# Attention products with the values as weights, and outputs and side parts alternating between two PSUM banks

### What is the reference?

```python
# mla, 6 heads (96-wide keys)
s = jnp.einsum('bqhd,bkhd->bhqk', qi, k) * scale
p = jax.nn.softmax(s, axis=-1)
o = jnp.einsum('bhqk,bkhe->bqhe', p, v)
# neighborhood ("na"), 6 heads: each token sees 8 x 16 neighbours, with a bias
p = jax.nn.softmax(s.reshape(...), axis=-1)
o = jnp.einsum('bhcrj,brcjhd->bchd', p, v_r)
# differential ("diff"), 4 heads: two softmaxes
a = p[:, :, 0] - lam * p[:, :, 1]
o = jnp.einsum('bhqk,bkhe->bqhe', a, v)
```

### What does the change do?

The products with the values swap operands: the weights are now the 64 columns of values and the 128 columns of probabilities stream. Even key blocks are summed in PSUM partitions 0 to 63, odd ones in 64 to 127, so the output is 64 by tokens, as two partial sums. Four query blocks fill a bank; banks 6 and 7 alternate, and side parts use the one that the outputs leave. ScalarE (na, mla) or VectorE (diff) copies each filled bank to SBUF, and TensorE multiplies it with two stacked 64x64 identities ("fold"), which adds the two halves and turns them back to tokens by 64; VectorE then divides half a head at a time. In each iteration the side part now comes after the product with the values. GpSimd's and VectorE's end of a head moves two or three iterations later.

```diff
@@ pe_weigh
-            if q == 0:
-                claim(6)
-                if kind == "mla":
-                    pe.wait_ge(*v_scaled.by(l, NT - 1))
+            if q == 0 and kind == "mla":
+                pe.wait_ge(*v_scaled.by(l, NT - 1))
+            if q % 4 == 0:
+                claim(out_bank(i))
             pe.wait_ge(*copied(l, i))
             for j in range(n):
-                last = mm(ps[:, 6, q * HV:(q + 1) * HV], turned_weights(i)[:, j * P:(j + 1) * P],
-                          v[:, t0 + j, hd * HV:(hd + 1) * HV], j == 0, j == n - 1)
+                last = mm(ps[64 * (j % 2):64 * (j % 2) + HV, out_bank(i), (q % 4) * P:(q % 4 + 1) * P],
+                          v[:, t0 + j, hd * HV:(hd + 1) * HV], turned_weights(i)[:, j * P:(j + 1) * P], j < 2, j >= n - 2)
             last.then_inc(*weighed.done(l, i))
-            if q == NT - 1:
-                bank_free[6] = o_moved.by(l, i // NT)
+            if q % 4 == 3:
+                bank_free[out_bank(i)] = out_copied(l, i // NT, q // 4)
...
+        def out_copy_waits(e, l, H, n):
+
+            e.wait_ge(*weighed.by(l, NT * H + 4 * n + 3))
+            if n or H:
+                e.wait_ge(*folded.by(l, H if n else H - 1, 1 - n))
+
+        def act_out_copy(l, H, n):
+            out_copy_waits(act, l, H, n)
+            fn(out_place(H)[:, :], ps[:, 6 + n, :], ACT.Copy).then_inc(*o_act.done(l, H, n))
+
+        def dve_out_copy(l, H, n):
+            out_copy_waits(dve, l, H, n)
+            dve.e.tensor_copy(out_place(H)[:, :], ps[:, 6 + n, :]).then_inc(*o_dve.done(l, H, n))
+
+        def pe_fold(l, H, n):
+            bank = put_side("fold", l, H, n)
+            if (H, n) == (0, 0):
+                pe.wait_ge(*consts_in.by("all"))
+            pe.wait_ge(*out_copied(l, H, n))
+            for c in range(4):
+                last = mm(ps[:, bank, c * HV:(c + 1) * HV], out_place(H)[:, c * P:(c + 1) * P], fold[:, :])
+            last.then_inc(*folded.done(l, H, n))
+            bank_free[bank] = o_moved.by(l, H, n)
...
+        side_bank, free_bank = {}, [7]
+
+        def out_bank(i):
+            return 6 + (i % NT // 4 if i >= 0 else 0)
+
+        def put_side(*part):
+            side_bank[part] = 6 if part[0] == "na" and part[2:] == (0, 0) else free_bank[0]
+            claim(side_bank[part])
+            return side_bank[part]
@@ pe_attention
-            for i in range(N_STEP + 3):
+            for i in range(N_STEP + 7):
+                free_bank[0] = 13 - out_bank(i - 3)
                 if i < N_STEP:
                     pe_scores(l, i, (0,))
+                if folded_at(i):
+                    pe_fold(l, *folded_at(i))
                 if kind_of(i - 2):
                     pe_turns(l, i - 2)
                 if kind_of(i) == "diff":
                     pe_scores(l, i, (1,))
-                next(beside, None)
                 if kind_of(i - 3):
                     pe_weigh(l, i - 3)
+                next(beside, None)
+            free_bank[0] = 7
+
+        def folded_at(i):
+
+            if i % 4 != 2 or i < NT + 2:
+                return None
+            return i // NT - 1, i % NT // 4
+
+        def out_of_four(i):
+
+            if i % 4 != 3 or i < NT - 1:
+                return None
+            return (i // NT, 0) if i % NT == 7 else (i // NT - 1, 1)
@@ act_attention
-            for i in range(N_STEP):
-                act_weights(l, i, (0,))
+            for i in range(N_STEP + 4):
+                if out_of_four(i) and HEADS[out_of_four(i)[0]][0] != "diff":
+                    act_out_copy(l, *out_of_four(i))
+                if i < N_STEP:
+                    act_weights(l, i, (0,))
@@ dve_attention
-                if i % NT == 3 and H >= 0:
-                    dve_finish(l, H)
+                if out_of_four(i) and HEADS[out_of_four(i)[0]][0] == "diff":
+                    dve_out_copy(l, *out_of_four(i))
                 if kind_of(i - 1) == "diff":
                     dve_inverse(l, i - 1)
                 if i < N_STEP:
                     dve_maxima(l, i)
+                if folded_at(i):
+                    if i % NT == 2 and HEADS[H][0] != "diff":
+                        dve_head_inverse(l, H)
+                    dve_finish(l, *folded_at(i))
...
@@ pool_attention
-                if i % NT == 4 and H >= 0:
+                if i % NT == 6 and H >= 0:
                     if HEADS[H][0] == "diff":
                         pool_finish_square(l, H)
                     else:
                         pool_finish(l, H)
-                if i % NT == 6 and H >= 0 and HEADS[H][0] == "diff":
-                    pool_finish(l, H)
+                if i % NT == 0 and H >= 1 and HEADS[H - 1][0] == "diff":
+                    pool_finish(l, H - 1)
```

More of the change, by code:

```diff
@@ L195, in build @@
         o_moved, o_pool, o_summed, gated = steps("o_moved"), steps("o_pool"), steps("o_summed"), steps("gated")
+        o_act, o_dve, folded = steps("o_act"), steps("o_dve"), steps("folded")
         g_turned, g_hi_done, g_parted, added = steps("g_turned"), steps("g_hi_done"), steps("g_parted"), steps("added")
@@ L217, in build @@
         rows, neg = sb("rows", 3.875, [P, NROWS]), sb("neg", 4.625, [P, LAYERS, 16])
-        minus_half, trig = sb("minus_half", 4.75, [P, P]), sb("trig", 5.25, [P, 2, NT, HROPE])
+        minus_half, fold = sb("minus_half", 5.1875, [P, 1]), sb("fold", 4.75, [P, HV])
+        trig = sb("trig", 5.25, [P, 2, NT, HROPE])
+        o_places = {n: sb(f"o_{n}", kb, [P, HALF]) for n, kb in (("na", W0 + 22), ("diff", A0 + 64), ("mla", A0 + 35))}
         ROPED = ("mla_q", "mla_k", "diff_q", "diff_k")
@@ L264, in build @@
         m_ssq, m_t = sb("m_ssq", SM, [P, NT, 2 * GROUP]), sb("m_t", SM + 0.1875, [P, NT, 2 * GROUP])
-        m_sq, m_sk, m_sp = (sb(f"m_{n}", SM + 0.375 + 0.09375 * j, [P, NT, GROUP]) for j, n in enumerate(("sq", "sk", "sp")))
+        m_sq, m_sk, m_sp = (sb(f"m_{n}", kb, [P, NT, GROUP]) for n, kb in (("sq", SM + 0.375), ("sk", 5.0), ("sp", 5.09375)))
         g3 = [sb(n, kb, [P, DT, S], F32R) for n, kb in (("g_hi", H0), ("g_lo", H0 + 32))]
@@ L417, in sp_consts @@
             sp.e.dma_start(ident[:, :], A["ident"]).then_inc(*consts_in.done("ident"))
+            sp.e.dma_start(fold[:, :], A["fold"]).then_inc(*consts_in.done("fold"))
             sp.e.dma_start(trig[:, :, :, :], A["trig"]).then_inc(*consts_in.done("trig"))
@@ L753, in pool_root @@
             pool.wait_ge(*pool_now[0])
-            pool.e.tensor_tensor(out, out, minus_half[:, 0:out.shape[-1]], ALU.pow).then_inc(*pool_done(of, *key))
+            pool.e.tensor_tensor(out, out, minus_half[:, 0:1].to_broadcast([P, out.shape[-1]]), ALU.pow).then_inc(*pool_done(of, *key))
         def pool_square(l, n, src, width):
@@ L1045, in pe_weigh, with out_place, out_copied @@
             last.then_inc(*weighed.done(l, i))
-            if q == NT - 1:
-                bank_free[6] = o_moved.by(l, i // NT)
-        def dve_finish(l, H):
+            if q % 4 == 3:
+                bank_free[out_bank(i)] = out_copied(l, i // NT, q // 4)
+        def out_place(H):
+            return o_places[HEADS[H][0]]
+        def out_copied(l, H, n):
+            return (o_dve if HEADS[H][0] == "diff" else o_act).by(l, H, n)
+        def out_copy_waits(e, l, H, n):
+            e.wait_ge(*weighed.by(l, NT * H + 4 * n + 3))
+            if n or H:
+                e.wait_ge(*folded.by(l, H if n else H - 1, 1 - n))
@@ L1051, in dve_finish @@
+        def dve_finish(l, H, n):
             kind, hd = HEADS[H]
-            half = hd % 2
-            out, src = ot[:, half, :, :], ps[:, 6, :].rearrange("p (t d) -> p t d", d=HV)
+            half, four = hd % 2, slice(4 * n, 4 * n + 4)
+            out, src = ot[:, half, four, :], ps[:, side_bank["fold", l, H, n], 0:4 * HV].rearrange("p (t d) -> p t d", d=HV)
             if H >= 2:
                 dve.wait_ge(*gated.by(l, H - 2))
-            dve.wait_ge(*weighed.by(l, NT * H + NT - 1))
+            dve.wait_ge(*folded.by(l, H, n))
@@ L1057, in dve_finish @@
             if kind == "diff":
-                dve.e.tensor_copy(out, src).then_inc(*o_moved.done(l, H))
+                dve.e.tensor_copy(out, src).then_inc(*o_moved.done(l, H, n))
                 return
             dve.wait_ge(*inverted.by(l, "head", H))
-            tt(out, src, rs[:, half, :, 0:1].to_broadcast([P, NT, HV]), ALU.mult).then_inc(*o_moved.done(l, H))
+            tt(out, src, rs[:, half, four, 0:1].to_broadcast([P, 4, HV]), ALU.mult).then_inc(*o_moved.done(l, H, n))
         def dve_head_inverse(l, H):
@@ L1074, in pool_finish_square @@
             out = ot[:, HEADS[H][1] % 2, :, :]
-            pool.wait_ge(*o_moved.by(l, H))
+            pool.wait_ge(*o_moved.by(l, H, 1))
             pool.wait_ge(*pool_now[0])
@@ L1090, in pool_finish @@
             else:
-                pool.wait_ge(*o_moved.by(l, H))
+                pool.wait_ge(*o_moved.by(l, H, 1))
             pool.wait_ge(*pool_now[0])
```

(62 more changed lines are left out.)

### Where does the old version spend its time?

How to read it: one execution, slowest core, us unless ns; L and a number is a source line. 1 busy time by engine, 2 the same in 40 slices (tenths; PEclk the granted TensorE clock), 3 DMA queues, 4 the chain that set the end, 5 groups by cost and what they waited for, 6 DMA issues and landing times.

```text
span 3294.0 us, 39617 instructions
## 1 busy us (share of the span) xinstructions
PE 3078.0 (93%) x16496; PEld 2574.0 (78%) x16496; DVE 1736.0 (53%) x2555; ACT 1145.6 (35%) x2003; POOL 388.2 (12%) x330
## 2 busy tenths in 40 slices
PE   5999999899998999998999998999778999999996
PEld 3998877788976988877798876776556888887885
DVE  7124467767665133577757634999554233333344
ACT  2222466653322222557653322233332111112232
POOL 0042023421000060024320000000000000000000
PEclk7999999899999999999999998999689999999998
DMA  5111100000242111100000121110032111112112
GB/s 228 47 45 48 51 30 1 1 1 14 90 152 88 45 52 36 54 20 1 1 13 2 63 97 39 29 50 22 1 108 66 52 51 45 47 49 80 50 47 74
DMA packets 50706, 163.85 MB, mean 50 GB/s; under 512 B 8272, under 2 KB 11872, under 8 KB 48480
## 3 DMA queue, kind: packets, MB, share of 16 engines
q1 hardware_dynamic: 50528, 161.33, 14.6%
HBM read 144.53 MB, written 16.78 MB: 49 GB/s over the span
## 4 chain that ended last, share of the span: by engine, by line
PE 78%; DVE 9%; ACT 8%; issue 2%; DMA 1%; POOL 0%; SPq 0%; DVEq 0%; ACTq 0%; POOLq 0%
PE ps L357 73%; PE ps L372 6%; ACT e L375 3%; DVE at_nm L941 2%; ACT pt L375 1%; DMA wa<-ada 1%; DVE acc_mod L384 1%; DVE x L384 0%; DVE na_s L934 0%; ACT na_k L375 0%; ACT stk L375 0%; DVE na_q L384 0%; DVE na_kl L384 0%; ACT na_s L375 0%; DMA w_raw<-w_out 0%
## 5 line engine op out<-in xcount | busy, mean ns | idle before, releaser
L375 ACT ACTIVATE w_hi<-w_raw 128x1024 fp32r<-128x1024 f32 (+3 forms) x155 | 150.4, 971 | 841.7 <-PE ps L357 817.4
L378 DVE TENSOR_TENSOR w_lo<-w_raw,w_hi 128x1024 fp32r<-128x1024 f32 (+3 forms) x155 | 176.5, 1139 | 435.3 <-ACT w_hi L375 435.0
L375 ACT ACTIVATE e<-ps,at_nm 128x1024 f32<-128x1024 f32 x224 | 249.4, 1114 | 356.6 <-DVE at_nm L941 329.1
L357 PE MATMUL ps<-h_hi,w_hi 128*128 128x512 f32 x1040 | 329.1, 398 | 45.6 <-DVE h_lo L378 23.5
L357 PE MATMUL ps<-w_hi,h_hi 128*128 128x512 f32 (+3 forms) x1024 | 356.8, 348 | 2.5 <-ACT lat_sq L375 1.7
L357 PE MATMUL ps<-w_lo,h_hi 128*128 128x512 f32 (+3 forms) x1024 | 354.1, 346 | 0.0
L357 PE MATMUL ps<-w_hi,h_lo 128*128 128x512 f32 (+3 forms) x1024 | 354.0, 346 | 0.0
L941 DVE TENSOR_REDUCE at_nm<-ps 128x1 f32<-128x1024 f32 x224 | 268.7, 1217 | 138.9 <-PE ps L357 137.9
L357 PE MATMUL ps<-h_lo,w_hi 128*128 128x512 f32 x1040 | 323.0, 392 | 0.0
L357 PE MATMUL ps<-h_hi,w_lo 128*128 128x512 f32 x1040 | 322.4, 391 | 0.0
L357 PE MATMUL ps<-stk,stk 96*128 96x512 f32 x832 | 256.8, 428 | 20.9 <-ACT stk L375 14.2
(11 more groups left out here) (352 smaller groups left out, 5172.8 us busy)
## 6 DMA issues: line engine op xcount, KB each, us to landing
wa<-ada SPq DMA_DIRECT2D x16, 1536.0 KB, 7.3
w_raw<-w_up SPq DMA_DIRECT2D x44, 512.0 KB, 3.5
w_raw<-w_out SPq DMA_DIRECT2D x24, 512.0 KB, 4.4
x_all<-x SPq DMA_DIRECT2D x24, 512.0 KB, 2.9
wd<-w_down SPq DMA_DIRECT2D x44, 256.0 KB, 2.6
na_bias<-na_bias SPq DMA_DIRECT2D x12, 768.0 KB, 4.2
x<-xT SPq DMA_DIRECT2D x16, 512.0 KB, 7.8
w_raw<-w_g SPq DMA_DIRECT2D x16, 512.0 KB, 3.5
```

Source lines behind the costliest of these rows:

```text
L357: return pe.e.matmul(out, lhsT, rhs, start=start, stop=stop)
L375: return act.e.activation(out, in_, func, **kw)
L378: return dve.e.tensor_tensor(out, a, b, op)
```

### What were the times without the change?

| | |
|---|---|
| time, median of 3 runs | 3294.17 us (3292.01 to 3298.63) |
| profiled execution: time | 3295.75 us |
| profiled execution: span | 3294.0 us |
| busy over the span: TensorE, VectorE, ScalarE, GpSimd | 93%, 53%, 35%, 12% |
| 500 to 620 us (mostly diff heads): TensorE, VectorE, ScalarE, GpSimd busy | 110.04, 91.07, 82.92, 55.36 us of 120 |
| 740 to 860 us (mla heads): the same | 116.80, 86.75, 41.70, 14.51 us of 120 |
| 1400 to 1500 us (na heads): the same | 95.06, 72.83, 60.86, 30.54 us of 100 |
| chain of work that ended last | TensorE 78%, VectorE 9%, ScalarE 8% |

### Faster or slower?

The kernel now needs 2.8% more time.

The changed kernel takes 3384.57 us (median of 4, 3379.42 to 3385.44) against 3293.09 us beside it: 1.028 times, 95% interval 1.0249 to 1.031, 91 us slower. The profiled execution has a span of 3377.6 us at a mean granted clock of 0.943, against 3294.0 us at 0.955.

A forecast was written before the change was run, and what follows sets the result against it. TensorE was taken to set the pace where products with the values run; gains of 62 us (last six heads), 22 us (diff) and 12 us (neighborhood) summed to 96 us, giving 3200 us, range 3135 to 3255.

The forecast's parts named there:

- The waits for shared PSUM banks: Neighborhood heads: each head pays a wait because VectorE reads a side part's second half one step late; 12 us gain left.
- the gain of a step: Time saved per step: 0.65 us in the last six heads, 0.35 us in diff, 0.34 us in neighborhood before bank waits.
- The prices of the products: TensorE: swapped products at 55 to 60 ns a record; folds 512 records at 119 ns, 61 us or 0.24 us a step.
- The strongest way to the other side: Products over 128 rows don't overlap between halves, some 150 ns a record; with folds near 3450 us; slower given 0.10.
- 12 us of gain: The 96 neighborhood steps: 0.34 us a step net of the fold, less a shared-bank wait in every head.
- 22 us faster: The 64 diff steps: only 0.35 us each, since VectorE carries two maxima and a mix and is close behind.

### Why was the prediction wrong?

I forecast 3200 us (3135 to 3255), 94 us faster; it became 3384.57 us, 1.028 times the time before. Two steps of the sum failed. The waits for shared PSUM banks had a price in the neighborhood heads alone, some 21 us, with no term for the folds' waits nor for the lower clock behind a wait. And the gain of a step was put at about twice its size.

**The main cause of the loss is that TensorE stands still more: the outputs and the folds, the extra products that put the outputs back into their layout, wait for PSUM banks that side parts hold.** (Side parts are the transposes and projections that prepare a later head.) Over five of the six mla heads and all other heads of both layers TensorE stood still for 50.8 us before and 134.0 us after, 83 of the 89 us by which these heads got longer; in the whole kernel it waited 48.2 us ahead of folds and 26.7 us ahead of neighborhood products. Its busy time there went from 935.4 to 940.9 us, although the products with the values lost 148 us and the folds added only 77 us: the mean granted clock fell from 0.96 to 0.92, and other records got longer (the projections of the mla queries, 128 records, from 38.7 to 46.2 us).

Two moves that kept every product and the two banks show it. With the neighborhood heads' side parts in other iterations the kernel took 3352.4 us, 32 us less; with the folds also put behind the transposes, 3299.19 us, another 53 us less. So 85 of the 91 us come from where side parts and folds stand. By the second move TensorE's waits ahead of folds fell from 54.6 to 8.4 us, but 24 us came back ahead of diff side parts; ScalarE's wait for the transposes ahead of an exponential fell from 54.7 to 17.0 us (27.1 us before the change, 62.0 us after it). Not all of the 53 us is shown to be waiting: the move also took the folds' own products out of the way of the transposes. With one product in each fold in place of four, and the waits as they were, the kernel took 3328.83 us, 56 us less. No run did both, and none gave the folds a bank of their own, so these amounts can't be added or told apart further. The swap alone, with fixed banks and the old order, already took 3363.22 us, 1.0207 times before.

**The prices of the products were right.** For the swapped product I took 55 to 60 ns a record from a later product of the same output form; it measured 53 ns (sixteen weight loads in 0.85 us), and the busy time of these products fell from 420.6 to 272.2 us. For the folds I took 0.24 us a step; a fold adds 0.83 us to every fourth mla step, 0.21 us a step. The strongest way to the other side that I named, that products over all 128 rows don't overlap, did not happen. The kernel got slower for another reason.

**The gain of a step was taken twice too high.** I forecast 0.65 us for an mla step with its share of the fold. A step without a fold went from 4.05 to 3.50 us, 0.55 us; a fold adds 0.83 us to every fourth (transposes 2.35 us behind the scores' start at 916.47 us, 1.52 us in steps without one). That leaves 0.55 - 0.83/4 = 0.34 us. I had compared lengths of records, 1.90 with 0.9 us; but the scores used to start 1.71 us after the group, and start 1.02 us after it now. What I left out besides are the joints: the weight loads stand still 0.17 us on either side of the group with 64-column weights. The Trainium skill, page TensorEngine Tiling (Array Packing), section Key Properties, says that changing the tiling mode drains TensorE. The trace agrees, with 0.17 us at each change; in these steps nothing of the kind is seen between scores and transposes, which both load 128 columns. Of five mla heads a layer only the last shows this gain in full, 34.1 us before and 31.5 us after. In the heads ahead of them folds wait up to 1.9 us, and the mean clock was 0.92 to 0.99 in seven of the ten mla heads, where it had been 1.00 in all ten; together the ten gained 1.2 us, where I had counted 52 us.

In a neighborhood step the product has only 8 or 10 records. Transposes, product and scores of such a step at full clock, first before, then after:

```profile
448.08 0.66 PE L372 MATMUL ps<-ident,na_s 128*128 128x128 f32 x4
448.58 1.00 PE L357 MATMUL ps<-v_na,na_pt 128*128 128x64 f32 x8
449.39 0.53 PE L357 MATMUL ps<-na_k,na_q 128*128 128x512 f32 x2
```

```profile
464.33 0.66 PE L375 MATMUL ps<-ident,na_s 128*128 128x128 f32 x4
...
464.91 0.66 PE L360 MATMUL ps<-na_pt,v_na 128*64 128x128 f32 x8
...
465.50 0.56 PE L360 MATMUL ps<-na_k,na_q 128*128 128x512 f32 x2
```

The group starts 0.08 to 0.09 us later behind the transposes and is 0.22 to 0.23 us shorter to the next group, 0.14 us a step or 1.1 us a head, less than the 1.9 us of its two folds. So in those heads the swap could not gain at all, where I had counted 0.34 us a step.

**The waits for shared banks were counted in one place and are in several.** I saw that neighborhood heads would wait for a side part that VectorE reads a step late, and put the loss so low that 12 us of gain were left; they lost 61.9 us. The wait is 2.5 us, and behind it TensorE ran at half its clock for some 7 us (four records 2.20 us long that take 1.24 us at full clock). I had no term for the lower clock. I also had none for the waits of the folds, which share a bank with the side parts of every kind of head and stand ahead of the transposes: 48.2 us. In the diff heads, where the next exponentials need those transposes, the fold's wait of up to 2.6 us and its own 0.95 us hold up the whole loop through VectorE and ScalarE: 28.0 us slower in place of 22 us faster. Giving the outputs one bank for good did not help much (3370.87 us): they waited 22.4 us for ScalarE's copy in place of 26.7 us for side parts.

**The place of the side part hardly matters in the sum.** With the side part ahead of the product again the kernel took 3379.81 us, 5 us less, which is not clear of the spread of the runs; in the profiled executions the diff heads lose 12.3 us by it and the others gain 17.1 us.

What stays open: how the 53 us of the folds' move divide between their waits and their products, and how the 5 us that are left at 3299.19 us divide. That version still has waits of its own, 28.8 us of them ahead of diff side parts that now wait until VectorE has read the fold, and the fifth neighborhood head of one layer at the lower clock.

### What carries over to other kernels?

When operands are swapped to fill TensorE's columns better, price what puts the output back into its layout, and the joints between groups of different tile forms, not the product alone: here 148 us less of product time did not make the kernel faster in any version that was run. Where a small new product shares a PSUM bank with work that another engine reads late, find who empties the bank and in which iteration, and put the product behind work that doesn't depend on it; moving the folds behind the transposes was worth 53 us here. A wait of TensorE is to be priced with the clock behind it.

### What did the runs show of the hardware?

A change between 128-column and 64-column weights cost 0.17 us in the weight loads each way (the mla steps of the changed kernel), which a sum over records doesn't show. Plain float32 products with 64 weight columns over all 128 rows, alternating between the output halves, ran at 53 ns a record of 128 streaming columns, against 119 ns for 128 weight columns and 64 streaming ones.

The lower clock can cost more than the wait ahead of it. The fifth head of one and the same kernel took 33.7 us at a mean granted clock of 0.75 and 26.2 us at 1.00, with the same work and the same wait of 2.10 us in it; the wait alone doesn't say whether the clock falls. The Trainium skill, page TensorE: Matmul & The Clock Gate, section Part 1: The HAM clock gate, says that the gate follows how busy the engine was lately and that the default is the throttled state; these rows agree in so far as neighborhood heads behind the first of a layer show less than 1.00 only in versions and heads with such waits, but some heads with a wait of 1 to 2.1 us stayed at 1.00.
